# Moving the fourth query chunk of two memory attentions behind the scores of head 2

## The diff under test

On TensorE, ScalarE and VectorE the fourth query chunk leaves `leads` and stands in head 0 of the loop, behind the scores of head 2 and in front of the values of head 0. The weight splits that used to follow the chunk (the fourth output chunk on ScalarE, the third on VectorE) are taken out of it by `split=False` and stand in head 1 of the loop.

```diff
--- before.py
+++ after.py
@@ -800,8 +800,9 @@
                 begin, chunk = linear(st.name, hl, pair_ready(norm_base(st.name)), steps=True)
                 attention(f"mem{layer}", q, k, v, prob, probT, None, 256,
                           {h: [kept, (S("acc_summed"), st.acc_base + h + 1)] for h in range(MEM_HEADS)},
-                          leads=[begin, lambda: chunk(2, 2), lambda: chunk(3, 3)],
-                          between={h: (lambda c=c, p=p: out_part(c, p)) for h, (c, p) in MEMORY_OPEN.items()})
+                          leads=[begin, lambda: chunk(2, 2), None],
+                          between={0: lambda: chunk(3, 3),
+                                   **{h: (lambda c=c, p=p: out_part(c, p)) for h, (c, p) in MEMORY_OPEN.items()}})
 
 
             pe.wait_ge(S("ones_loaded"), 16)
@@ -1072,7 +1073,7 @@
                 last = nc.scalar.activation(lowp[:, :, 0:width], acc[:, par, :, width:2 * width], ACT.Copy)
                 last.then_inc(S("acc_low"), 1)
 
-            def linear(name, post=None, flush=None, width=T, steps=False, late=False):
+            def linear(name, post=None, flush=None, width=T, steps=False, late=False, split=True):
 
 
                 st = STAGE[name]
@@ -1085,7 +1086,7 @@
                             post(c, known)
                     elif known % st.per_acc == 0 and post:
                         post(known // st.per_acc, known // st.per_acc)
-                    if st.base + known + RING < N_CHUNKS and not (late and known == st.chunks - 1):
+                    if st.base + known + RING < N_CHUNKS and split and not (late and known == st.chunks - 1):
                         split_hi(st, c + RING, known + RING)
 
                 if steps:
@@ -1311,9 +1312,12 @@
                         out_hi(h // per_group)
 
             def memory_attention(layer, prob, probT, dest):
-                chunk = linear(f"memq{layer}", steps=True)
+                st = STAGE[f"memq{layer}"]
+                chunk = linear(st.name, steps=True)
+                last = linear(st.name, steps=True, split=False)
                 attention(f"mem{layer}", 1 / 16, prob, probT, lambda at, n: dest[:, at:at + n, 0:T],
-                          leads=[lambda: (chunk(0, 0), chunk(1, 1)), lambda: chunk(2, 2), lambda: chunk(3, 3)])
+                          leads=[lambda: (chunk(0, 0), chunk(1, 1)), lambda: chunk(2, 2), None],
+                          between={0: lambda: last(3, 3), 1: lambda: split_hi(st, 3 + RING, 3 + RING)})
 
             def log_sigmoid(z, za_, zl_, sem, first):
 
@@ -1602,7 +1606,7 @@
                 V.tensor_tensor(dst, acc[:, par, :, 0:width], lowp[:, :, 0:width], ALU.add).then_inc(S("acc_summed"), 1)
 
             def linear(name, dest=None, before=None, early=None, post=None, flush=None, width=T, straight=False,
-                       steps=False, combine=None, urgent=None):
+                       steps=False, combine=None, urgent=None, split=True):
 
 
                 st = STAGE[name]
@@ -1627,7 +1631,7 @@
                         total(st, a, ka, dest(a) if dest else None, width)
                         if early:
                             early(a, ka)
-                    if st.base + known + AHEAD < N_CHUNKS and (name, known) not in (("pw2", 0), ("foxo", 0)):
+                    if split and st.base + known + AHEAD < N_CHUNKS and (name, known) not in (("pw2", 0), ("foxo", 0)):
                         split_lo(st, c + AHEAD, known + AHEAD)
                     if (name, known) in ADA_TILE:
                         ada_tile(ADA_TILE[name, known])
@@ -1876,9 +1880,9 @@
                     ahead()
                 add_to_x(dn, gain)
 
-            def plain(name, t, steps=False):
+            def plain(name, t, steps=False, split=True):
                 return linear(name, dest=lambda a: t[:].rearrange("p (c j) t -> p c j t", j=2)[:, a, :, :],
-                              steps=steps)
+                              steps=steps, split=split)
 
             def rows(name, t, steps=False):
                 return linear(name, dest=lambda a: t[:].rearrange("p r (c n) -> p r c n", n=T)[:, :, a, :],
@@ -1933,9 +1937,12 @@
                 return lambda part, at, n: dest[:, first + at:first + at + n, part * T:(part + 1) * T]
 
             def memory_attention(layer, queries, prob, dest):
-                chunk = plain(f"memq{layer}", queries, steps=True)
+                st = STAGE[f"memq{layer}"]
+                chunk = plain(st.name, queries, steps=True)
+                last = plain(st.name, queries, steps=True, split=False)
                 attention(f"mem{layer}", 1 / 16, prob, in_hl(dest, 0),
-                          leads=[lambda: (chunk(0, 0), chunk(1, 1)), lambda: chunk(2, 2), lambda: chunk(3, 3)])
+                          leads=[lambda: (chunk(0, 0), chunk(1, 1)), lambda: chunk(2, 2), None],
+                          between={0: lambda: last(3, 3), 1: lambda: split_lo(st, 3 + AHEAD, 3 + AHEAD)})
 
             def ada_tile(m):
```

## The computation

```python
def memory_cross_attention(h, mem_n, w_q, w_k, w_v, w_o):
    B, S, _ = h.shape
    q = (h @ w_q).reshape(B, S, MEM_HEADS, MEM_HEAD_DIM)
    k = (mem_n @ w_k).reshape(B, MEM_LEN, MEM_HEADS, MEM_HEAD_DIM)
    v = (mem_n @ w_v).reshape(B, MEM_LEN, MEM_HEADS, MEM_HEAD_DIM)
    s = jnp.einsum("bshd,bmhd->bhsm", q, k).astype(jnp.float32) / math.sqrt(MEM_HEAD_DIM)
    p = jax.nn.softmax(s, axis=-1)
    o = jnp.einsum("bhsm,bmhd->bshd", p.astype(v.dtype), v).reshape(B, S, D_MODEL)
    return o @ w_o

def first_block(...):
    ...
        h = rmsnorm(x, norm_mem_g[l])
        mem_n = rmsnorm(mem, norm_memsrc_g[l])
        x = x + memory_cross_attention(h, mem_n, mem_wq[l], mem_wk[l], mem_wv[l], mem_wo[l])
        h = rmsnorm(x, norm_ff_g[l])
        x = x + sqrelu_mlp(h, ff_w1[l], ff_w2[l])
    ...
```

## Where the time went without the edit

| what | value |
|---|---|
| median of 3 runs | 1500.7 us (1500.23 to 1503.94) |
| profiled execution, its own time | 1500.1 us |
| span in the profile | 1498.3 us |
| TensorE matmul busy | 1464.4 us, 98% |
| VectorE busy | 1088.0 us, 73% |
| ScalarE busy | 682.6 us, 46% |
| granted TensorE clock, mean | 0.991 |
| TensorE waits in the memory attention of layer 0 (225 to 285 us) | 0.8 on probT, 0.8 on hM, 0.2 on prob |
| the same in layer 1 (630 to 682 us) | 0.8 on probT, 0.8 on hB, 0.2 on prob |

### One profiled run, no edit

The page is one execution under the profiler, slowest core; times in us unless marked ns, Lnnn a source line. Parts: engine busy times, 40 slices in busy tenths (PEclk is TensorE's granted clock), DMA queues, the critical chain, the costliest instruction groups (busy, mean ns, idle before and its releaser), DMA issues.

```text
span 1498.3 us, 21849 instructions
## 1 busy us (share of the span) xinstructions
PE 1464.4 (98%) x8588; PEld 1277.3 (85%) x8588; DVE 1088.0 (73%) x1630; ACT 682.6 (46%) x891; POOL 31.5 (2%) x20
## 2 busy tenths in 40 slices
PE   7999999999999999999999999999999999999997
PEld 6878888888889777888888998878888888888887
DVE  3799356698777666557887669998568768798754
ACT  2223255455334444545554345554444356455542
POOL 0000000000000000000000000000005200000000
PEclk9999999999999999999999999999989999999999
DMA  8544433355675434434557747767554435466451
GB/s 325 191 158 163 161 127 141 113 194 194 249 264 201 154 119 167 141 113 141 196 196 263 269 167 282 268 224 258 209 187 153 143 118 183 169 253 216 146 175 66
DMA packets 60191, 279.31 MB, mean 186 GB/s; under 512 B 6632, under 2 KB 8105, under 8 KB 35274
## 3 DMA queue, kind: packets, MB, share of 16 engines
q1 hardware_dynamic: 55672, 266.49, 51.0%
q10 hardware_dynamic: 4434, 11.64, 2.2%
HBM read 273.89 MB, written 4.19 MB: 186 GB/s over the span
## 4 chain that ended last, share of the span: by engine, by line
PE 84%; DVE 10%; DMA 3%; ACT 2%; issue 1%; DVEq 0%; SPq 0%; ACTq 0%
PE acc L452 34%; PE acc L454 17%; PE acc L473 10%; DVE wsplit L1588 3%; PE acc L491 3%; PE acc L492 3%; PE acc L493 3%; DMA ada_w<-in_ada 3%; PE stat L666 3%; PE acc L587 2%; DVE ada_w L1947 2%; PE stat L772 2%; PE score L734 1%; PE acc L591 1%; DVE tsum L1602 1%
## 5 line engine op out<-in xcount | busy, mean ns | idle before, releaser
L452 PE MATMUL acc<-hA,wsplit 128*128 128x512 f32 x1664 | 592.5, 401 | 3.9 <-DVE tsum L1602 2.4
L454 PE MATMUL acc<-hA,wsplit 128*128 128x256 f32 x1664 | 465.6, 280 | 0.0
L1062 ACT ACTIVATE wsplit<-raw 128x2048 fp32r<-128x2048 f32 (+2 forms) x206 | 365.9, 1777 | 200.5 <-PE acc L454 157.2
L1588 DVE TENSOR_TENSOR wsplit<-raw,wsplit 128x2048 fp32r<-128x2048 f32 (+2 forms) x206 | 436.7, 2123 | 13.7 <-ACT wsplit L1062 13.7
L452 PEld LDWEIGHTS acc<-hA,wsplit 128*128 128x128 f32 x1664 | 313.5, 188 | 83.2 <-issue 4.6
L454 PEld LDWEIGHTS acc<-hA,wsplit 128*128 128x128 f32 x1664 | 314.7, 189 | 0.4
L452 PE MATMUL acc<-hid,wsplit 128*128 128x512 f32 x648 | 226.7, 392 | 0.0
L454 PE MATMUL acc<-hid,wsplit 128*128 128x256 f32 x648 | 182.7, 282 | 0.0
L1072 ACT ACTIVATE lowp<-acc 128x512 f32<-128x512 f32 x118 | 69.0, 585 | 200.8 <-PE acc L454 172.5
L452 PEld LDWEIGHTS acc<-hid,wsplit 128*128 128x128 f32 x648 | 121.7, 188 | 25.5
L454 PEld LDWEIGHTS acc<-hid,wsplit 128*128 128x128 f32 x648 | 122.5, 189 | 0.2
(11 more groups left out here) (287 smaller groups left out, 2112.3 us busy)
## 6 DMA issues: line engine op xcount, KB each, us to landing
raw<-in_gu SPq DMA_DIRECT2D x44, 1024.0 KB, 4.9
ada_w<-in_ada SPq DMA_DIRECT2D x144, 256.0 KB, 4.7
raw<-in_up SPq DMA_DIRECT2D x32, 1024.0 KB, 4.9
raw<-in_down SPq DMA_DIRECT2D x32, 1024.0 KB, 4.9
raw<-in_dn SPq DMA_DIRECT2D x32, 704.0 KB, 4.1
raw<-in_pw SPq DMA_DIRECT2D x8, 1024.0 KB, 6.1
raw<-in_memk SPq DMA_DIRECT2D x8, 1024.0 KB, 4.8
raw<-in_memv SPq DMA_DIRECT2D x8, 1024.0 KB, 5.3
```

The costliest lines, as they stand in the source:

```text
L452: nc.tensor.matmul(dst.rearrange("p (s t) -> p s t", s=2), w, h, start=start, stop=False, skip_group_check=True)
L454: return nc.tensor.matmul(dst[:, 0:T], lo_w, h[:, 0, :], start=False, stop=stop, skip_group_check=True)
L1062: nc.scalar.activation(wsplit[:, slot, 0, 0:elems_of(n)], raw[:, slot, 0:elems_of(n)], ACT.Copy).then_inc(S("w_hi"), 1)
L1588: V.tensor_tensor(wsplit[:, slot, 1, 0:e], src, wsplit[:, slot, 0, 0:e].bitcast(F32), ALU.subtract).then_inc(S("w_lo"), 1)
```

## Measured

New time over old: 1.007, so slower.

| | before | after |
|---|---|---|
| median | 1501.72 us (6 runs, 1500.23 to 1503.94) | 1512.53 us (6 runs, 1508.98 to 1514.23) |
| ratio to before | | 1.007, 95% interval 1.0058 to 1.0082 |
| profiled execution, own time | 1500.1 us | 1510.27 us |
| span | 1498.3 us | 1508.5 us |
| TensorE matmul busy | 1464.4 us | 1465.9 us |

What follows compares the result with a forecast made beforehand. TensorE, busy for 98% of the span, was taken to bound the kernel where the change acts. Per layer 4.3 + 0.1 + 1.5 - 1.8 = 4.1 us, twice is 8 us: 1508.7 us, between 1504.2 and 1511.5.

Steps and rivals of the forecast that it cites:

- The uncovered softmax: TensorE, after the scores of head 1, idles until head 0's probabilities are ready for turning: 4.3 us new idle per layer.
- Three old waits won back: TensorE's waits of 0.81, 0.24 and 0.78 us go, covered by the chunk in its new place: 1.8 us back per layer.
- The scores of head 3 waiting for the chunk's sums: On TensorE, head 3's scores need the moved chunk's sums, a copy and two VectorE operations: 0.1 us per layer.
- The moved split in front of turned head 2: ScalarE's 1.90 us split stands between head 3's exponentials and the copy of turned head 2: TensorE idles 1.5 us per layer.
- The clock: Idle gaps of 4 us could lower TensorE's granted clock, 0.991 over the kernel, pushing past 1511 us; no term in the sum.
- The rival that the loss of the gap and the gains behind it cancel: VectorE normalises head 0 some 2 us sooner, waits behind vanish whole: about 1501 us; chance 0.12 within 0.3%, 0.03 faster.

## Looking back

### Why the prediction missed

The kernel got slower by 10.8 us (1501.7 to 1512.5 us). The prediction had said 8 us slower, 1508.7 us, between 1504.2 and 1511.5. The direction and the place were right; the sum lacked a term.

The main cause: the fourth query chunk, 5.5 us of matmuls, had stood in front of the turning of head 0 and covered that head's softmax. With it moved, TensorE stands idle for 4.28 us in each of the two layers until VectorE has normalised head 0, and then runs at half clock for about 3 us (3.2 and 2.7 us). With the chunk moved and the weight splits following it directly, as before the change, the kernel took 1513.3 us; with the chunk in its old place and only the weight splits moved it took 1501.0 us, the same as before.

- **The uncovered softmax, forecast 4.3 us per layer: right.** The trace shows 4.28 us in both layers. VectorE's order sets it: the probabilities of head 0 stand behind the sums of chunk 2, a split of 2.28 us and the maximum of head 1. With that split taken behind the normalising, the gap was 2.08 us and the kernel took 1504.6 us. The Trainium skill, "TensorE: Matmul & The Clock Gate", section "Architectural detail: the array is 16× 32×32, not 1× 128×128", says that ScalarE and VectorE are strict FIFO; this trace agrees, since head 0's exponentials had ended at 241.24 and their normalising started at 246.66.
- **Three old waits won back, forecast 1.8 us: too small.** All three went. Read from start to start they had held 2.4 us: from the scores of head 2 to the values of head 0 it took 2.70 us, from the scores of head 3 to the values of head 1 2.66 and from the values of head 0 to the turning of head 1 2.23, where 1.73, 1.73 and 1.72 are enough when nothing waits.
- **The scores of head 3 waiting for the chunk's sums, forecast 0.1 us: right in size.** From the turning of head 1 to the scores of head 3 it took 0.69 us instead of 0.50.
- **The moved split in front of turned head 2, forecast 1.5 us: right in size, 1.58 and 1.59 us.** The last step of the path was another one: the prediction counted up to ScalarE's copy of turned head 2, which ended at 265.96, and the profile names VectorE's part of head 1's output, which ended at 266.19. Both stand behind ScalarE's moved split. With both splits one head later, where ScalarE stood idle, the wait was gone in both layers. That kernel took 1509.1 us, 8.2 us more than the kernel before measured beside it; its interval overlaps that of the changed kernel, so only the trace shows this gain.
- **The clock, left out of the sum: the step that failed.** The prediction had an idle gap of 4.3 us in each layer and put what it does to the clock at nothing, without a reason; a lower clock stood there only as a risk beyond the range. The granted clock fell to 0.50, 4.0 us into the gap in layer 0 and 3.6 us into it in layer 1. From start to start that cost 1.7 us in layer 0 (0.47 in the transposes of head 0, 1.12 in the scores of head 2, 0.10 in the chunk behind them) and 1.4 us in layer 1 (0.47 and 0.91). With 36 throwaway matmuls in the gap the clock stayed at 1.00, both groups had their old lengths, and the kernel took 1507.4 us, 5.1 us less; the traces of the two layers account for 2.9 us of that, the rest is not traced. The two ratios to before, 1.007 (1.0058 to 1.0082) and 1.0038 (1.0023 to 1.0053), don't overlap. In the Trainium skill the same page says, in "What's actually happening", that "the default state is throttled, and activity releases the throttle"; the trace agrees, with 1.2 GHz granted behind the gap and 2.4 GHz again once the matmuls had run for 3.2 us. By it the sum would have had a further term in each layer.

The stretch from the scores of head 1 to the values of head 3 grew by 5.4 us in layer 0 and 5.1 us in layer 1. Without the clock's 1.7 and 1.4 us that is 3.7 us in each, under the forecast of 4.1; with it, 10.5 us in the profiled pair instead of 8.2. So the missing term was partly hidden by the waits won back, which were put 0.6 us too low.

That the range was passed comes from two more things. The forecast started from 1500.7 us, the median of three executions of the kernel before, and six gave 1501.7. And the profiled execution of the changed kernel took 1510.3 us, inside the range, while the six had a median of 1512.5. The low clock doesn't always cost the same: in the profiles of three kernels with the gap of 4.28 us, two layers each, it cost 1.4 to 2.9 us per gap. The six executions show it as well: the fastest, 1508.98 us, had a mean granted clock of 0.991 and the slowest, 1514.23 us, 0.987. An estimate from these means: 0.004 of 1510 us is about 6 us, as large as the spread of 5.3. In which stages the clock was low in the executions without a trace is not shown.

The rival that the loss of the gap and the gains behind it cancel was wrong: the gap of 4.28 us alone is larger than the 2.4 us of waits that the change removed. Its condition was VectorE some 2 us earlier at head 0's normalising. With that made true by hand the kernel was still 2.9 us slower than before, 1504.6 us.

### What to carry to other kernels

Filler work between two dependent steps of the busiest engine is priced by what it covers where it stands, not by the wait that it will cover elsewhere: here a chunk left a place worth 4.3 us to close waits of 0.81, 0.24 and 0.78 us. Look in the other engine's order for what the uncovered step stands behind; moving one split of 2.28 us behind the critical operation gave back 7.9 of 10.8 us. Where a new idle gap of some us on TensorE enters a sum, put the half clock behind it into the sum as a term, with a range of its own. The trace of the kernel before can give that range: read the granted clock of the stretches behind its existing waits. Here it had already fallen to 0.50 behind waits of 1.87 and 1.93 us.

### What the runs showed of the hardware

- The granted clock fell in or right behind every one of the six profiled gaps of 4.28 and 4.29 us (two layers of three kernels). It stayed at 1.00 behind the 2.08 us gaps profiled and the waits of 1.6 us in these two attentions.
- A short wait is no protection. In the kernel before, elsewhere in the kernel, the clock was at 0.50 behind a wait of 1.93 us, until 10.2 us into the work, and behind one of 1.87 us, from 0.3 to 3.7 us into the work. Once, near 485.7, it fell while TensorE was busy: the last wait, of 0.70 us, had ended 7.4 us earlier, and the engine was running its smallest matmuls. Behind the same wait of 1.87 us (at 1254.26) it stayed at 1.00 in the profile of the changed kernel. The lines of the kernel before, each wait with a stretch behind it:

```profile
1086.45 0.39 PE L587 MATMUL acc<-wsplit,hA 128*128 128x32 f32 x1 [1.93 <-DVE hA L1775]
1088.00:1096.00 8.00, 8.00 (x31) 7.33 (x32) 3.63 (x6) 2.25 (x3) 0.00 (x0) 0.50 0.47 155
1243.18 1.38 PE L772 MATMUL stat<-probT,inV 128*128 128x256 f32 x4 [1.87 <-DVE hA L1911]
1244.00:1246.00 2.00, 1.76 (x9) 1.50 (x8) 1.07 (x2) 1.39 (x2) 0.00 (x0) 0.50 0.57 221
```

- The fall doesn't come at a fixed point: 4.0 us into the idle time in layer 0 of the changed kernel, about 2.1 us into it (246.4, idle since 244.3) in layer 0 of the kernel with both weight splits one head later. So the 2.08 us gap may have been spared only in some executions: the ten runs with VectorE's split moved spread from 1499.12 us, at a mean granted clock of 0.994, to 1508.92 us, at 0.988.
- The fall needn't come within the gap at all. In the kernel with the chunk alone moved the four transposes behind the 4.29 us gap still took 0.66 us at full clock, and then the scores of head 2 took 3.51 us.
- The same gap cost different amounts: the clock was low for 3.2 us of work in layer 0 of the changed kernel and for 2.7 us in layer 1, and for 4.6 and 5.6 us in the kernel with both weight splits one head later. That a kernel with such gaps spreads more is not shown: the changed kernel spread over 5.3 us in six runs, the kernel before over 3.7 us in six and 5.4 us in 22.
